# State space mixer: the root of the output norm goes ahead of the gate's second tanh on ScalarE, the sums of squares one matmul ahead of the last projection's end

## The chip, the cores and the metric

One core of a Trainium2 chip. The metric is the time of one execution on the device in microseconds; shown are the median of three runs and one further execution, the profiled one, from which all rows of the trace come.

## The reference, cut to what matters

Two layers run over 512 prompt tokens and 8 sample tokens (520 columns). The change touches the mixer of layer 1, for each of 8 groups of 256 channels:

```python
z, xbc, dt = split_cols(h @ w_in, (C_INNER, C_CONV_DIM, C_HEADS))
...
y, ssm_new = ssd_chunked(xs, dt, ...)
y = y + d_skip.astype(f32)[:, None] * xs.astype(f32)
y = y.reshape(bsz, t_len, C_INNER) * jax.nn.silu(z.astype(f32))
y = rms_norm(y.reshape(bsz, t_len, C_GROUPS, C_INNER // C_GROUPS),
             w_gnorm.reshape(C_GROUPS, C_INNER // C_GROUPS)).reshape(bsz, t_len, C_INNER)
return y.astype(h.dtype) @ w_out, ...
```

So the output of each group is gated by silu(z) and divided by the root of the mean of its squares over the group's 256 channels.

## The kernel before, in words

Everything is fp32 and held with features on partitions and tokens along the free dimension. A block of columns of `h @ w_in` is called a unit: 128 columns, 8 blocks of the contraction, two halves of 260 tokens, so 16 matmuls of 128x260 (`unit`, L538 to L556; the trace records each matmul twice). The two halves of unit n go to PSUM banks 0 and 1 or 2 and 3, by the parity of n. Weights come through a ring of eight slots that SyncE refills when the counter `units_multiplied` says that a unit is done.

Every group needs six units: two of x, one of B, one of C, and two of the gate z. They are software-pipelined by a group: while group g is mixed, the six units of group g+1 are projected. TensorE's program for that is `ssd_mix`: transposes of the convolved B and x (`ssd_tokens`), `project(0)`, the products of C and B (`ssd_cb`), `project(1)` to `project(3)` (with the samples' `sample_y` between the matmuls of the last of them, which first waits for VectorE's stepped sample states), `ssd_intra`, `project(4)`, `ssd_inter`, `project(5)`, and `ssd_norm`, which sums the squares of the group's gated output with a matrix of ones. Groups 1 to 6 run in a hardware loop of three turns with two groups in each; groups 0 and 7 stand outside it. In group 7 nothing is left to project; its steps are parts of the output product (`last_project`, `out_ahead`).

ScalarE, in order, at the end of a group (`mix` in its block, L1387 to L1450): `gate(nxt, 1 - d, 0)` (tanh of the next group's first z unit), the two squares of the gated output, `gate(nxt, 1 - d, 1)` (tanh of the second z unit, after `project(5)`), a root of one element whose only effect is that the table with the root is loaded (L1445), and, once the sums of squares are there, the two halves of the root into `ystd` (L1447, L1449). The next group begins with a copy (`btok`) and exponentials, for which a table is loaded again (L1399).

VectorE (`mix` in its block) finishes a group with the sum of the two squares, then `gate(nxt, 1 - d, 1)`, which turns tanh into silu as soon as ScalarE has the tanh; then the next group: `tabg`, `ssamp`, `sxdt`, `xdt` (from the transposes of x), `normed` of the group before (reciprocal of `ystd` and two products), the first tap sums of the convolution of the group after, and the eight steps of the sample states (L2050), for which GpSimd fetches and decays data after `sxdt`.

All orders are written out by hand; the engines meet at semaphores. TensorE's transposes of x wait for `y_std_low` and `y_std`, since they overwrite the banks from which the root is read.

Of the kernel before, what the change touches and what calls it, by code (L numbers as in the profile page):

```python
# [148 lines left out]
def build(nc, A):  # L149
    ctx = ExitStack()  # L150
    with ctx:
        sems = {}

        def sem(name):
            if name not in sems:
                sems[name] = ctx.enter_context(nc.semaphore(name))
            return sems[name]
# [101 lines left out]
        m = ExitStack()  # L259
# [75 lines left out]
        def lo(n):  # L335
            return B[2 * (n % 2)][:, 0:LO]
# [198 lines left out]
        def _(pe):  # L535
# [17 lines left out]
            def bank_free(n, more=0):  # L553

                if n >= 2:
                    pe.wait_ge(copied[n % 2], turns_before(n) + more)  # L556
# [8 lines left out]
            def normed(r):  # L565

                return lambda k, high: (hn_ready, HN_BEFORE[r] + k + 1 + (0 if r in LATE_ROOT else DC * high))
# [7 lines left out]
            def project():  # L575

                w = at[0]
                if w >= U_OUT0:
                    return
                at[0] += 1  # L580
                n = T_ATT + w if w < U_GLA else T_GLA + w - U_GLA
                if w == U_GLA:
                    gates()
                bank_free(n)
                unit(w, n, w % RING, w // RING + 1, hn,
                     ready=normed(0) if w == 0 else None)

            def gates():

                n = T_GATE  # L590
                bank_free(n)
                pe.wait_ge(late_consts_in, 16 * len(LATE_CONSTS))
                for cols, half in MATMULS:
                    for k in range(DC):
                        x = mm(half(n)[0:RANK], wglow[:, k], hn[:, k, cols], start=k == 0, stop=k == DC - 1)
                x.then_inc(sem("glow_summed"), 1)
# [400 lines left out]
            def ssd_cb(g, d):  # L997

                pe.wait_ge(sem("btok_ready"), g + 1)
                for t in range(NT):  # L1000
                    x = mm(B[6][:, t * P:(t + 1) * P], conv[:, d, 2, t * P:(t + 1) * P],
                           conv[:, d, 3, t * P:(t + 1) * P], start=True, stop=True)
                x.then_inc(sem("cb_ready"), 1)
# [46 lines left out]
            def ssd_norm(g):  # L1050
                pe.wait_ge(sem("ysq_ready"), g + 1)
                for j, cols in enumerate((slice(0, LO), slice(LO, T))):
                    x = mm(B[4 + j][:, 0:cols.stop - cols.start], ones, ysq[:, 0, cols], start=True, stop=True)
                x.then_inc(sem("ysq_summed"), 1)

            def ssd_mix(g, d, project, products=2 * DC):

                if not isinstance(g, int) or g > 0:
                    pe.wait_ge(sem("y_read"), g)
                ssd_tokens(g, d)  # L1060
                project(0)
                ssd_cb(g, d)
                project(1)
                project(2)
                project(3, sample_y(g, d, products))
                ssd_intra(g)
                project(4)
                ssd_inter(g, d)
                project(5)
                ssd_norm(g)  # L1070

            ssd_project(0, 0, ready=normed(2))

# [25 lines left out]
            def out_ahead(j, part, between=None):  # L1099

                n, w = T_OUT1 + j, 2 * j + part
                if part == 0:
                    bank_free(n)
                else:
                    pe.wait_ge(sem("yout_ready"), CG - 1)
                pe.wait_ge(ring_in[w], 16 * (U_SSD // RING + (CG if w < SSD_UNITS else 0) + 1))
                blocks = range(DC if part == 0 else DC - 2)
                for cols, bank in MATMULS:
                    for k in blocks:
                        x = mm(bank(n), ring[:, w, k], yout[:, part * DC + k, cols], start=part == 0 and k == 0,  # L1110
                               stop=part == 1 and k == DC - 3, skip_group_check=True)
                        m = k + len(blocks) * (cols.start > 0)
                        if between is not None and m < 2 * len(blocks) - 1:
                            between(m)
                if w == 0:
                    x.then_inc(units_multiplied, 1)
                elif part == 1:
                    x.then_inc(sem("parts_multiplied"), 1)

            def last_project(step, between=None):  # L1120

                for j, part in (((0, 0),), ((1, 0),), ((0, 1),), ((1, 1),), ((2, 0),), ((2, 1), (3, 0)))[step]:
                    out_ahead(j, part, between)

            ssd_mix(CG - 1, 1, last_project, 2 * (DC - 2))
            out_ahead(3, 1)
# [22 lines left out]
        def _(act):  # L1149
            run = nc.scalar.activation  # L1150
            tally = Tally(act)
            step = sem("act_step")
# [228 lines left out]
            def gate(g, d, i):  # L1381
                n = T_SSD + 4 + i
                act.wait_ge(units_multiplied, g * SSD_UNITS + (U_SSD + 4 + i + 1))
                run(gz[:, d, i, 0:LO], lo(n), ACT.Tanh, scale=0.5).then_inc(cstep, 1)
                run(gz[:, d, i, LO:T], hi(n), ACT.Tanh, scale=0.5).then_inc(sem("z_tanh"), 1)

            def mix(g, d, nxt):  # L1387

                act.wait_ge(sem("ssd_turned"), g + 1)
                if not (isinstance(g, int) and g == 0):  # L1390
                    act.wait_ge(sem("states_kept"), g)
                    act.wait_ge(sem("y_scaled"), g)
                run(flat(btok[:]), B[6][:], ACT.Copy).then_inc(sem("btok_ready"), 1)

                act.wait_ge(sem("ssamp_read"), g + 1)
                act.wait_ge(sem("cums_in"), g * 16 + 16)
                for j in range(CJ):
                    rows = slice(CHD * (j % 2), CHD * (j % 2) + CHD)
                    run(efeat[rows, j // 2, :], flat(seg[:, j])[rows, P:TP], ACT.Exp).then_inc(  # L1399
                        sem("decays_featured"), 1)  # L1400
                act.wait_ge(sem("decays_featured"), g * 4 + 4)

                def bounded(j):

                    for t in range(NT):
                        own = F_CUM + CJ * t + j
                        ins = run(seg[:, j, t], seg[:, j, t], ACT.Relu, scale=-1.0, bias=tabg[:, own:own + 1])
                    ins.then_inc(sem("seg_bounded"), 1)

                heads = (2, 3, 0, 1)  # L1410

                def decays(i):
                    act.wait_ge(sem("seg_bounded"), g * 4 + (i + 1))
                    run(flat(seg[:, heads[i]]), flat(seg[:, heads[i]]), ACT.Exp, scale=-1.0).then_inc(
                        sem("seg_expd"), 1)

                bounded(heads[0])
                if nxt is not None:
                    conv_in(nxt, 0)
                bounded(heads[1])  # L1420
                decays(0)
                if nxt is not None:
                    conv_tanh(nxt, 1 - d, 0)
                decays(1)
                bounded(heads[2])
                if nxt is not None:
                    conv_in(nxt, 1)
                bounded(heads[3])
                decays(2)
                if nxt is not None:  # L1430
                    conv_tanh(nxt, 1 - d, 1)
                decays(3)
                if nxt is not None:
                    conv_in(nxt, 2)
                    conv_tanh(nxt, 1 - d, 2)
                    conv_in(nxt, 3)
                    conv_tanh(nxt, 1 - d, 3)
                    conv_tanh_samples(nxt, 1 - d)
                    gate(nxt, 1 - d, 0)
                act.wait_ge(sem("y_gated"), g + 1)  # L1440
                run(ysq[:, 0], yT[:, 0], ACT.Square).then_inc(mstep, 1)
                run(ysq[:, 1], yT[:, 1], ACT.Square).then_inc(sem("y_squared"), 1)
                if nxt is not None:
                    gate(nxt, 1 - d, 1)
                run(root[:], eps[:, 0:1], ACT.Sqrt).then_inc(mstep, 1)  # L1445
                act.wait_ge(sem("ysq_summed"), g + 1)
                run(ystd[:, 0:LO], B[4][:, 0:LO], ACT.Sqrt, bias=eps[:, 0:1], scale=1.0 / GW).then_inc(  # L1447
                    sem("y_std_low"), 1)
                run(ystd[:, LO:T], B[5][:, 0:HI], ACT.Sqrt, bias=eps[:, 0:1], scale=1.0 / GW).then_inc(  # L1449
                    sem("y_std"), 1)  # L1450

            conv_in(0, 0)
            for j in range(4):
# [865 lines left out]
```

## Time and profile before

| what | value |
|---|---|
| median of 3 runs | 1800.07 us (1799.7 to 1803.81) |
| profiled execution, its own time | 1800.76 us |
| its span in the trace | 1799.0 us |
| mean granted TensorE clock | 0.982 of full speed |
| busy, TensorE / VectorE / ScalarE / GpSimd | 95% / 57% / 22% / 7% |

The span is what the trace covers; the execution's own time lies 1.8 us above it. Times in rows are microseconds from the span's start. An engine's busy share is over the whole span; what a step is worth is read from the waits at its place.

### The profile page before, as it was taken

What the parts mean: (1) busy time and instruction counts of PE and PEld (TensorE: products, weight loads), DVE (VectorE), ACT (ScalarE), POOL (GpSimd) and SP (SyncE); (2) the same over time, 40 slices, a digit from 0 to 9 for tenths busy, and PEclk for the clock granted to TensorE, in tenths of its full rate; (3) what the DMA queues carried; (4) which work ended last, traced back from release to release, by engine and by line L of the source; (5) the groups of instructions that cost most, each with busy time, mean ns of one, the idle gap of its engine ahead of it and who ended that gap; (6) DMA issues with size and microseconds to landing.
All of it is one profiled execution on the core that took longest, in us unless ns stands there. A gap on an engine that the chain in (4) does not pass through costs nothing.

```text
span 1799.0 us, 22733 instructions
## 1 busy us (share of the span) xinstructions
PE 1715.2 (95%) x8378; PEld 1445.0 (80%) x8378; DVE 1019.3 (57%) x1885; ACT 393.3 (22%) x968; POOL 129.4 (7%) x205
## 2 busy tenths in 40 slices
PE   6999999899999999989999999999999999999994
PEld 5776747777888888878888888888888788888883
DVE  4554775565643554545777788787433564445454
ACT  2222012023300221011344324444011320022100
POOL 1000210000000000000111101111000000000001
PEclk9999999899999999998999999999999999999997
DMA  8221531055546654531434333344132332453311
GB/s 276 71 71 58 195 105 61 14 178 196 199 152 257 236 232 181 195 127 55 146 132 156 137 138 105 132 155 175 41 128 95 117 152 82 164 187 118 117 47 48
DMA packets 50257, 244.32 MB, mean 136 GB/s; under 512 B 7624, under 2 KB 10776, under 8 KB 45040
## 3 DMA queue, kind: packets, MB, share of 16 engines
q1 hardware_dynamic: 37392, 123.75, 19.8%
q0 software_dynamic: 12624, 119.21, 17.1%
q8 instruction: 59, 0.97, 0.2%
q14 instruction: 38, 0.31, 0.1%
q10 hardware_dynamic: 144, 0.09, 0.0%
HBM read 227.56 MB, written 82.53 MB: 172 GB/s over the span
## 4 chain that ended last, share of the span: by engine, by line
PE 89%; DVE 7%; issue 1%; DMA 1%; ACT 1%; DVEq 0%; POOL 0%; SPq 0%; ACTq 0%
PE bank L941 43%; PE bank L547 32%; PE bank L1110 3%; PE bank L1014 1%; PE bank L1032 1%; PE bank L1037 1%; PE bank L693 1%; DMA ring<-units 1%; DVE rstd L1492 1%; PE bank L1046 1%; DVE yrstd L2006 1%; PE bank L1080 1%; PE bank L650 1%; DVE ss L2050 0%; PE bank L605 0%
## 5 line engine op out<-in xcount | busy, mean ns | idle before, releaser
L547 PE MATMUL bank<-hn,ring 128*128 128x260 f32 x2304 | 546.8, 391 | 7.0 <-DVE hn L1511 4.9
L547 PEld LDWEIGHTS bank<-hn,ring 128*128 128x128 f32 x2304 | 431.4, 192 | 77.2 <-issue 13.0
L941 PE MATMUL bank<-hid,ring 128*128 128x260 f32 x1024 | 231.0, 382 | 0.0
L941 PEld LDWEIGHTS bank<-hid,ring 128*128 128x128 f32 x1024 | 194.6, 190 | 29.9
L941 PE MATMUL bank<-hid,ssum 128*128 128x260 f32 x768 | 174.2, 382 | 0.0
L941 PEld LDWEIGHTS bank<-hid,ssum 128*128 128x128 f32 x768 | 145.9, 190 | 22.4
L941 PE MATMUL bank<-hn,ring 128*128 128x260 f32 x512 | 125.6, 388 | 1.8 <-DVE hnt L1781 1.8
L941 PE MATMUL bank<-hnt,ring 128*128 128x260 f32 x512 | 123.0, 382 | 0.0
L1801 DVE TENSOR_TENSOR u<-bank,p1c 128x260 f32<-128x260 f32 x48 | 20.6, 429 | 175.5 <-PE bank L941 173.5
L941 PE MATMUL bank<-hnt,ssum 128*128 128x260 f32 x512 | 118.3, 383 | 1.4 <-DVE hid L1810 1.4
L941 PEld LDWEIGHTS bank<-hn,ring 128*128 128x128 f32 x512 | 99.0, 193 | 17.9 <-DVE hnt L1781 2.2
L941 PEld LDWEIGHTS bank<-hnt,ssum 128*128 128x128 f32 x512 | 97.5, 191 | 16.9 <-DVE hid L1810 1.8
L941 PEld LDWEIGHTS bank<-hnt,ring 128*128 128x128 f32 x512 | 97.3, 190 | 14.9
L1317 ACT ACTIVATE hid<-hid 128x260 f32<-128x260 f32 x96 | 40.3, 420 | 253.8 <-DVE hid L1807 175.4
L1806 DVE TENSOR_TENSOR u<-bank,u 128x260 f32<-128x260 f32 x48 | 20.6, 429 | 122.5 <-PE bank L941 122.4
L1968 DVE SCALAR_TENSOR_TENSOR conv<-xe,pg,conv 128x512 f32<-128x512 f32 x96 | 72.2, 752 | 3.4
L1329 ACT ACTIVATE p1c<-bank 128x260 f32<-128x260 f32 x48 | 18.5, 385 | 251.8 <-PE bank L941 251.8
L547 PE MATMUL bank<-mixT,ring 128*128 128x260 f32 x224 | 56.1, 410 | 6.2 <-DVE h L1753 6.2
L941 PE MATMUL bank<-hn,ssum 128*128 128x260 f32 x256 | 61.5, 383 | 0.2
L1767 DVE TENSOR_TENSOR ssum<-ring 128x512 f32<-128x512 f32 x64 | 44.3, 692 | 28.9 <-DMA ring<-units 26.9
L547 PEld LDWEIGHTS bank<-mixT,ring 128*128 128x128 f32 x224 | 44.8, 203 | 17.0 <-DVE h L1753 8.0
L547 PE MATMUL bank<-yout,ring 128*128 128x260 f32 x256 | 56.3, 382 | 0.0
(353 smaller groups left out, 2060.4 us busy)
## 6 DMA issues: line engine op xcount, KB each, us to landing
ring<-units SPq DMA_DIRECT2D x224, 512.0 KB, 4.3
seg<-cums POOLq DMA_DIRECT2D x8, 1024.0 KB, 4.6
ss<-ssm POOLq DMA_DIRECT2D x8, 1024.0 KB, 7.7
xb<-sxs POOLq DMA_DIRECT2D x8, 1024.0 KB, 4.8
out_ssm<-ss POOLq DMA_DIRECT2D x8, 1024.0 KB, 5.9
out_win_k<-cache_k POOLq DMA_DIRECT2D x8, 1022.0 KB, 8.8
out_win_v<-cache_v POOLq DMA_DIRECT2D x8, 1022.0 KB, 6.3
gath<-cache_k POOLq DMA_DIRECT2D x12, 256.0 KB, 6.5
```

Of the source, the lines that this page charges most:

```text
L547: x = mm(half(n), ring[:, s, k], src[:, first + k, cols], start=start and k == blocks[0], stop=last and k == blocks[-1])
L650: x = mm(B[MIXED][AD * e:AD * e + AD, kt * P:TP], vtok[:, kt, AD * e:AD * e + AD], pt[:, e, PT_AT[kt]:PT_AT[kt] + TP - kt * P], start=kt = ...
L693: x = mm(B[5][rows, :], spt[:, i, b, :], slot[n % SLOTS][:, i], start=False, stop=b % (NB // 2) == NB // 2 - 1 and i == NBR - 1, skip_grou ...
L941: x = mm(bank[:, 0:LO], weight(m, w, q % (DC // 2)), operand(m, q), start=q == 0 and m not in (2, 3), stop=q == every - 1, skip_group_chec ...
L1014: x = mm(B[6][:, n:n + 1], flat(ss0[:, b, 2 * i:2 * i + 2, :]), conv[:, d, 3, TP + b:TP + b + 1], start=True, stop=True, skip_group_check= ...
L1110: x = mm(bank(n), ring[:, w, k], yout[:, part * DC + k, cols], start=part == 0 and k == 0, stop=part == 1 and k == DC - 3, skip_group_chec ...
L1317: ins = run(out, src, ACT.Relu)
L1329: run(p1c[:], B[4][:, 0:LO], ACT.Copy).then_inc(sem("p1_copied"), 1)
L1767: first = tick(V.tensor_tensor(ssum[:, s, 0], a21, a22, ALU.add), "vec_step")
L1801: do(V.tensor_tensor(u2[:], B[5][:, 0:LO], p1c[:], ALU.add), "banks_read")
L1806: do(V.tensor_tensor(u3[:], B[7][:, 0:LO], u2[:], ALU.add), "banks_read")
L1968: cdo(V.scalar_tensor_tensor(out, xe[:, j, tap:tap + TP], pg[:, d, 4 * j + tap:4 * j + tap + 1], out, ALU.mult, ALU.add), "taps_done" if t ...
```

## The change

It moves two things. On TensorE, `ssd_norm` of a group no longer follows `project(5)` but is issued inside it, ahead of its last matmul (`unit` calls `between(m)` after matmul m, counted from 0, and `products - 2` is 14 of 16). In group 7, where `products` is 12, it comes after matmul 10 of the part `(3, 0)` of `out_ahead`, and the hook is kept from `(2, 1)`. On ScalarE, the loading root and the two real roots go ahead of `gate(nxt, 1 - d, 1)`.

```diff
@@ ssd_mix
-                project(5)
-                ssd_norm(g)
+                project(5, lambda m: ssd_norm(g) if m == products - 2 else None)
@@ last_project
-                    out_ahead(j, part, between)
+                    out_ahead(j, part, between if part == 0 or step != 5 else None)
@@ mix (ScalarE)
                 run(ysq[:, 1], yT[:, 1], ACT.Square).then_inc(sem("y_squared"), 1)
-                if nxt is not None:
-                    gate(nxt, 1 - d, 1)
                 run(root[:], eps[:, 0:1], ACT.Sqrt).then_inc(mstep, 1)
...
                     sem("y_std"), 1)
+                if nxt is not None:
+                    gate(nxt, 1 - d, 1)
```

TensorE at the end of a group in the loop (`bank<-hn,ring` is a unit's matmul, `bank<-conv,st` is `ssd_inter`, `bank<-turns,normc` is the sum of squares):

```order
 L1046 MATMUL bank<-conv,st 128x128 x6
-L547 MATMUL bank<-hn,ring 128x260 x16
+L547 MATMUL bank<-hn,ring 128x260 x15
 L1053 MATMUL bank<-turns,normc 128x260 x2
+L547 MATMUL bank<-hn,ring 128x260
```

One matmul of the last unit now stands behind the two of the sum.

TensorE in group 7, from `ssd_inter` to the last parts of the output product:

```order
 L1046 MATMUL bank<-conv,st 128x128 x6
-L1110 MATMUL bank<-yout,ring 128x260 x28
+L1109 MATMUL bank<-yout,ring 128x260 x23
 L1053 MATMUL bank<-turns,normc 128x260 x2
-L1110 MATMUL bank<-yout,ring 128x260 x12
-L1133 MATMUL bank<-yout,ring 128x260 x16
+L1109 MATMUL bank<-yout,ring 128x260 x17
+L1132 MATMUL bank<-yout,ring 128x260 x16
```

The sum is issued five matmuls earlier than it was, and those five follow it.

ScalarE at the end of the loop's second group and the start of the next one, before (`turns<-yT` are the squares, `gz<-bank` the gate's tanh, `efeat<-seg` the first exponentials):

```order
L1442 ACTIVATE turns<-yT 128x520
L1383 REGISTER_ALU
L1384 ACTIVATE gz<-bank 128x260
L1385 ACTIVATE gz<-bank 128x260
L1445 ACT_TABLE_LOAD
L1445 ACTIVATE root<-normc 128x1
L1447 ACTIVATE ystd<-bank,normc 128x260
L1449 ACTIVATE ystd<-bank,normc 128x260
```

and with the change:

```order
L1441 ACTIVATE turns<-yT 128x520
L1442 ACT_TABLE_LOAD
L1442 ACTIVATE root<-normc 128x1
L1444 ACTIVATE ystd<-bank,normc 128x260
L1446 ACTIVATE ystd<-bank,normc 128x260
L1382 REGISTER_ALU
L1383 ACT_TABLE_LOAD
L1383 ACTIVATE gz<-bank 128x260
L1384 ACTIVATE gz<-bank 128x260
```

The table load that stood ahead of `efeat` now stands ahead of the gate's tanh; the number of loads is the same.

## Rows read from the trace of the kernel before

**Rows 1.** The page: its chain that ended last, shares of the span by engine.

```profile
PE 89%; DVE 7%; issue 1%; DMA 1%; ACT 1%; DVEq 0%; POOL 0%; SPq 0%; ACTq 0%
```

**Rows 2.** Waits of TensorE, 840 to 1320 us: total, times, longest.

```profile
PE bank L993 <- ACT ystd L1447: 7.7, 7, 1.1
```

**Rows 3.** Timeline around the end of group 1: start, duration, engine, line; idle before, releaser.

```profile
959.46 7.18 PE L547 MATMUL bank<-hn,ring 128*128 128x260 f32 x32
...
964.19 0.62 ACT L1442 ACTIVATE turns<-yT 128x520 f32<-128x520 f32 x1
964.84 0.70 DVE L2118 TENSOR_TENSOR turns<-turns 128x520 f32<-128x520 f32 x1 [0.44 <-ACT turns L1442]
...
966.47 1.04 PE L1053 MATMUL bank<-turns,normc 128*128 128x260 f32 x4
966.67 0.39 ACT L1384 ACTIVATE gz<-bank 128x260 f32<-128x260 f32 x1 [1.86 <-PE bank L547]
966.96 0.38 ACT L1385 ACTIVATE gz<-bank 128x260 f32<-128x260 f32 x1
...
967.36 1.28 ACT L1445 ACT_TABLE_LOAD   x1
...
967.78 0.42 DVE L1999 SCALAR_TENSOR_TENSOR gz<-gz,bank 128x260 f32<-128x260 f32 x1
...
968.76 0.46 ACT L1447 ACTIVATE ystd<-bank,normc 128x260 f32<-128x260 f32 x1
...
969.12 0.47 ACT L1449 ACTIVATE ystd<-bank,normc 128x260 f32<-128x260 f32 x1
...
969.28 1.10 PE L993 MATMUL bank<-ident,conv 128*128 128x128 f32 x8 [1.11 <-ACT ystd L1447]
```

**Rows 4.** Timeline of group 2: sample states stepped, first sample product inside project(3).

```profile
985.12 4.13 DVE L2050 SCALAR_TENSOR_TENSOR ss<-xb,conv,ss 128x256 f32<-128x256 f32 x8
...
992.58 0.28 PE L1014 MATMUL bank<-conv,ss 128*128 128x1 f32 x2
```

**Rows 5.** Timeline of group 3, the first after a turn of the loop, to the next project(5).

```profile
1014.90 7.18 PE L547 MATMUL bank<-hn,ring 128*128 128x260 f32 x32
...
1023.23 0.42 DVE L1999 SCALAR_TENSOR_TENSOR gz<-gz,bank 128x260 f32<-128x260 f32 x1
...
1027.52 0.21 DVE L2029 COPY tabg<-tab 128x100 f32 x1 [3.87 <-issue]
...
1043.84 4.22 DVE L2050 SCALAR_TENSOR_TENSOR ss<-xb,conv,ss 128x256 f32<-128x256 f32 x8
...
1048.11 0.70 PE L547 MATMUL bank<-hn,ring 128*128 128x260 f32 x2 [0.36 <-DVE ss L2050]
...
1071.30 7.18 PE L547 MATMUL bank<-hn,ring 128*128 128x260 f32 x32
```

**Rows 6.** Timeline of VectorE, the other turn of the loop (start of group 5).

```profile
1139.55 0.21 DVE L2029 COPY tabg<-tab 128x100 f32 x1 [4.08 <-issue]
```

**Rows 7.** DMA queues, 1023 to 1028 us: packets, MB, share.

```profile
q14 instruction: 2, 0.02, 1.0%
```

**Rows 8.** Timeline of TensorE and VectorE, group 7 and after it.

```profile
1262.70 4.13 DVE L2050 SCALAR_TENSOR_TENSOR ss<-xb,conv,ss 128x256 f32<-128x256 f32 x8
...
1270.29 0.28 PE L1014 MATMUL bank<-conv,ss 128*128 128x1 f32 x2
...
1303.13 1.04 PE L1053 MATMUL bank<-turns,normc 128*128 128x260 f32 x4
...
1311.09 7.25 PE L1133 MATMUL bank<-yout,ring 128*128 128x260 f32 x32 [1.66 <-DVE h L1753]
```

**Rows 9.** Timeline of TensorE at a norm of the second MLP.

```profile
1427.15 2.10 PE L562 MATMUL bank<-rstd,normc 128*128 128x260 f32 x4 [3.61 <-DVE rstd L1492]
```

**Rows 10.** Busy time by stretch: PE, PEld, DVE, ACT, POOL, then PEclk, DMA share, GB/s.

```profile
1426.80:1430.20 3.40, 3.05 (x7) 2.48 (x8) 0.29 (x1) 0.00 (x0) 0.00 (x0) 0.50 0.27 108
436.90:443.60 6.70, 5.72 (x13) 4.55 (x14) 0.82 (x2) 0.11 (x1) 0.00 (x0) 0.50 0.99 410
```

## The prediction

> **What bounds the kernel now.** I read the page first: the chain that ended last is TensorE for 89% of the span [rows 1], so an edit is worth what it takes from, or adds to, TensorE's gaps. The waits of TensorE over the mixer of layer 1 come next. Their largest entry is the one that this change aims at: the transposes of x at the start of a group wait for ScalarE's root, 7 times, 7.7 us in all, 1.1 each [rows 2]. The timeline of one such place shows why [rows 3]. `project(5)` starts at 959.46. The squares are summed by 965.54, the matmuls of the sum run from 966.47 to 967.51, and meanwhile ScalarE takes the second tanh (966.67 to 967.34) and only then loads the root's table (967.36, 1.28 us). The root comes at 968.76, and TensorE goes on at 969.28 after 1.11 us of idling.
>
> The other place to look at is VectorE. It waits for the same second tanh before it may close the group (its last product ends at 968.20) and begin the next. How late it can be is seen where TensorE next needs it, at the stepped sample states ahead of `project(3)`. In an ordinary group these are ready at 989.25, and the first sample product, one matmul into `project(3)`, runs at 992.58 [rows 4]: nearly 3 us of slack. After a turn of the loop it is otherwise. VectorE's first instruction of the new turn starts 3.87 us after its last one of the old turn, waiting for nothing that the profile shows, and 4.08 us at the other turn [rows 5, 6]. In that stretch two packets of an instruction queue land [rows 7], so I take it for the fetch of the loop's code. There the slack is used up: TensorE waits 0.36 us for the states [rows 5]. So of the 7 boundaries with a wait, 2 are turns of the loop (groups 3 and 5 begin), 4 are ordinary (1, 2, 4, 6), and one leads to group 7.
>
> **TensorE's order.** No work is added. The 16 matmuls of `project(5)` take 7.18 us, 0.45 each, so the sum starts 0.45 us earlier: at 966.02 instead of 966.47, and ends at 967.06. Its input is there at 965.54, so this holds, with about 0.3 us to spare. The last matmul ends where the sum ended; the two other sets of transposes follow unchanged.
>
> **ScalarE's order.** The squares end at 964.81 [rows 3]. The load of 1.28 then runs under `project(5)`, is over by 966.1, and costs nothing. The roots start at 967.09 and take 0.83 (968.76 to 969.59 in the rows), so the first half is done at 967.6. The transposes of x could start at 968.17, where they would have started without the wait: **1.11 us gained** per boundary, if nothing else is late. Now the tanh needs its table back. The load runs from 967.94 to 969.22, the tanh pair takes 0.67 and ends at 969.91, against 967.34: **2.57 us later**. The load ahead of the exponentials is gone, so ScalarE itself loses nothing after that.
>
> **VectorE, the price.** Its last product of the group ends at 970.77 instead of 968.20, and everything queued behind it starts 2.57 us later.
>
> Ordinary boundaries. The next group starts on VectorE at about 970.87, 0.1 after that product. What then follows I take from the group after a turn, where VectorE already starts late and sets the pace: from its first instruction (1027.52) to the next `project(5)` (1071.30) it is 43.78 us [rows 5]. That puts the next `project(5)` at 1014.65; it was at 1014.90 [rows 3, 5]. So of 1.11 only 0.25 stays; with the other turn a little less. I take 0.2 a boundary, 0.8 for four; the bounds are 0 and 1.11.
>
> The boundary to group 7. No taps of a next group are computed there, and the slack at the sample states is larger: 1266.83 against a first product at 1270.29 [rows 8]. I take 1.0 (bounds 0.3 and 1.11).
>
> Turns of the loop. The fetch starts only when the branch is reached, behind the delayed product, so I put the whole 2.57 on the stepped states: 1048.06 [rows 5] becomes 1050.63. TensorE already waited there, so each turn costs 2.57 more than before, and the 1.11 gained ahead of it only lengthens the wait. Two turns: **5.1 us lost**; the bounds are a gain of 0.2 (the fetch hidden, as an ordinary boundary) and a loss of 3.9 each (2.57 and one more load of 1.28).
>
> The Trainium skill, page "Runtime: NRT & Kernel Launch", section "Instruction fetch mechanics", says that a taken branch to code outside the two pages held makes the engine wait for the fetch of the target; the rows of the two turns agree, with 3.87 and 4.08 us. By that rule the delay is passed on in full; without it the turns would gain 0.2 each.
>
> **TensorE's clock.** At a turn TensorE would now be ready at 1048.11 - 0.36 - 1.11 = 1046.64 and wait until 1050.63: 4.0 us. The trace has gaps like that elsewhere: after 3.61 us without work at a norm [rows 9] the granted clock shows 0.50, the 1.2 GHz level, for a stretch of 3.4 us [rows 10], and four records of the same 128x260 product take 2.10 us there instead of 1.04 [rows 3, 9]. At another norm the 0.50 stretch is 6.7 us long [rows 10]. A stretch of 3.4 at half speed costs 1.7; some 0.3 of that falls into waits for VectorE that this group has anyway (the 0.36 shows their size). I take 1.4 a turn, **2.8 us lost** (bounds 0 and 3.3 a turn).
>
> **Group 7's sum.** It moves by five matmuls, 2.2 us. The root's chain ends earlier by as much, and TensorE's wait of 1.66 at L1133 [rows 8] goes: **1.7 gained** (bounds 1.0 and 1.7). Late next would be the residual sum of the part that TensorE itself has just ended; it is off by less than one step.
>
> **The sum.** -0.8 - 1.0 + 5.1 + 2.8 - 1.7 = +4.4 us. It is made against the profiled execution (1800.76, 0.7 above the median, its span 1799.0); I put it on the median: 1800.07 + 4.4 = **1804.5 us**. About 0.3%, 5.4 us, can be told from no change, so that is hardly on the side of no change.
>
> **Rivals.** (1) VectorE's lateness never reaches TensorE: the fetch overlaps with the wait for the tanh, and the work after it catches up. Then 7 x 1.1 and 1.7 are gained, 9.4 us: 1790.7 (1789.5 to 1794). For it speak the 3 us of slack in ordinary groups; against it, that TensorE already waits at both turns. Chance 0.09.
>
> (2) The fetch is hidden, but VectorE's chain bounds every group as computed: six boundaries at 0.2, with 1.0 and 1.7 besides, the turns' 0.2 each among them: -3.9, 1796.2. That the fetch's time seems to begin at VectorE's own last product speaks against it. Chance 0.12.
>
> (3) Slower: the second load cannot start right behind the roots but waits until they have drained, so that the tanh comes later still. If that is one more 1.28, it passes from the edge of the slack straight to TensorE: the ordinary boundaries turn from -0.2 to +1.1 (4.3 in all), the last to about zero, the turns cost 5.2 each with the clock, and 1.7 is gained: +13, 1813. It decides from about 0.3 us of delay on. Against it: the load at 967.36 starts 0.02 after the tanh pair's end at 967.34 [rows 3]. Chance 0.08.
>
> The Trainium skill, page "ScalarE: Activation LUTs", section "What ACT_TABLE_LOAD costs", gives 1.28 us for the load and 1.38 for a drain at every switch; by that rule the third rival would come out near 1814. The trace shows the first figure and no drain.
>
> **How the numbers follow.** My case has 0.71. In it the clock may stay up (1801.7) or fall for longer, so it spans 1800.5 to 1808.5, and 0.32 of its 0.71 lies above 1805.5. Faster by over 0.3% (below 1794.7): nearly all of rival 1 and a little of 2, 0.10. Slower: 0.32 and rival 3 with its 0.08, 0.40. The rest, 0.50, is no change that can be told. The range is 1796.0 to 1808.5: it takes in the second rival and leaves out the first and third.
>
> **What would show it.** Right: the waits of the x transposes on `ystd` gone or nearly; the load ahead of L1383 and VectorE's last product 2.5 us later; TensorE waiting for L2050 in ordinary groups too, and about 4 us at the two turns, with a granted clock of 0.50 behind them; no wait at the first product after group 7. Wrong: waits on L2050 no longer than now at the turns (then it is faster), or a gap between the roots and the load (then slower).

## The result, and the profile after

The changed kernel takes 1815.99 us (median of 18 runs, 1806.06 to 1832.4), the kernel before 1802.48 (18 runs, 1797.16 to 1815.34). The ratio is 1.007, with a 95% interval from 1.0047 to 1.0093: slower by 0.5 to 0.9%. The forecast was 1804.5 with a range up to 1808.5, no change or a little slower. The profiled execution took 1810.98 us, its span is 1809.2, 10.2 above that of the kernel before.

Lines of the changed kernel's file stand one above those of the kernel before. First TensorE's waits from 840 to 1330 us (total, times, longest), which answer to [rows 2]:

```profile
PE bank L547 <- DVE ss L2049: 7.4, 4, 3.3
PE bank L985 <- ACT tab L1469: 1.7, 1, 1.7
```

Besides the row of [rows 2] and the setup, the kernel before has in this stretch:

```profile
PE bank L1133 <- DVE h L1753: 1.7, 1, 1.7
PE bank L547 <- DVE ss L2050: 1.1, 2, 0.7
```

The 7.7 us for the root are gone, and so is the wait of 1.66 behind group 7 [rows 8]. In their place stands the wait ahead of `project(3)` for VectorE's stepped states: 7.4 us at four places, where it was 1.1 at two. The other row of the changed kernel is the one-time setup ahead of group 0, 1.7 us in both. In sum TensorE's waits fall by 3.1 us, from 12.2 to 9.1.

The timeline at the end of group 1, against [rows 3]:

```profile
966.54 1.04 PE L1053 MATMUL bank<-turns,normc 128*128 128x260 f32 x4
...
967.61 0.48 ACT L1444 ACTIVATE ystd<-bank,normc 128x260 f32<-128x260 f32 x1 [0.79 <-PE bank L1053]
...
967.99 0.47 ACT L1446 ACTIVATE ystd<-bank,normc 128x260 f32<-128x260 f32 x1
...
968.48 1.28 ACT L1383 ACT_TABLE_LOAD   x1
968.51 1.04 PE L993 MATMUL bank<-ident,conv 128*128 128x128 f32 x8
...
970.06 0.38 ACT L1384 ACTIVATE gz<-bank 128x260 f32<-128x260 f32 x1
...
970.88 0.42 DVE L1998 SCALAR_TENSOR_TENSOR gz<-gz,bank 128x260 f32<-128x260 f32 x1
971.22 0.21 DVE L2028 COPY tabg<-tab 128x100 f32 x1
```

The order is as forecast: sum, root, transposes of x without a wait, then the table's reload and the tanh. Measured from the sum's start (which now stands 0.45 earlier in `project(5)`), VectorE's second gate product ends at 4.76 us; it was 1.73 [rows 3]. Less the 0.45 that is 2.58 later, against the 2.57 forecast. The load starts 0.02 behind the second root (967.99 + 0.47): no drain shows.

The turn of the loop into group 3 and the other turn, against [rows 5, 6]; rows of VectorE and TensorE:

```profile
1014.95 6.74 PE L547 MATMUL bank<-hn,ring 128*128 128x260 f32 x30
...
1021.52 1.04 PE L1053 MATMUL bank<-turns,normc 128*128 128x260 f32 x4
...
1025.87 0.42 DVE L1998 SCALAR_TENSOR_TENSOR gz<-gz,bank 128x260 f32<-128x260 f32 x1
...
1029.09 0.21 DVE L2028 COPY tabg<-tab 128x100 f32 x1 [2.80 <-issue]
...
1045.40 4.22 DVE L2049 SCALAR_TENSOR_TENSOR ss<-xb,conv,ss 128x256 f32<-128x256 f32 x8
...
1049.67 1.23 PE L547 MATMUL bank<-hn,ring 128*128 128x260 f32 x2 [3.21 <-DVE ss L2049]
...
1070.66 2.83 PE L1032 MATMUL bank<-seg,xdt 128*64 128x128 f32 x32
...
1172.96 0.71 PE L547 MATMUL bank<-hn,ring 128*128 128x260 f32 x2 [3.33 <-DVE ss L2049]
...
1183.74 2.28 PE L1032 MATMUL bank<-seg,xdt 128*64 128x128 f32 x32
```

TensorE's gap is there at both turns, 3.2 and 3.3 us, where the kernel before had 0.36 and 0.72. What follows differs. From the first matmul of `project(3)` to the products of seg it is 10.78 us at the second turn and 20.99 at the first, for the same instructions. The busy time by stretch tells why (PE, PEld, DVE, ACT, POOL, then the granted clock, the DMA share and GB/s):

```profile
1048.60:1052.00 3.40, 2.33 (x7) 1.94 (x8) 3.21 (x6) 0.00 (x0) 0.00 (x0) 0.50 0.23 93
...
1064.00:1068.00 4.00, 4.00 (x14) 3.42 (x14) 0.00 (x0) 0.00 (x0) 0.00 (x0) 0.50 0.00 0
1068.00:1072.50 4.50, 4.50 (x26) 3.64 (x28) 1.73 (x4) 0.73 (x3) 0.60 (x1) 0.50 0.35 142
1072.50:1076.00 3.50, 3.50 (x30) 3.04 (x27) 3.03 (x8) 0.86 (x2) 0.00 (x0) 1.00 0.88 267
1173.00:1176.50 3.50, 3.50 (x21) 3.21 (x22) 3.36 (x5) 0.00 (x0) 0.00 (x0) 1.00 0.00 0
```

At the first turn the clock fell to 1.2 GHz in the gap and stayed there for 23.9 us, through the whole of `project(3)` with the one-column sample products between its matmuls and into the products of seg; at the second turn it stayed up, behind a gap no shorter and with the same instructions after it. That one stretch costs 10.2 us up to the products of seg (20.99 less 10.78) and some 0.6 more in them (2.83 against 2.28): 10.8, about the whole difference of the spans. That the two are about equal is chance, since TensorE also waits 3.1 us less. The half-clock time of the whole span, estimated from the granted clocks (0.974 and 0.982), is about 94 us against 65, so some 5 us of it besides this stretch were added outside the mixer, where the change does nothing.

The runs point the same way without a trace. The mean granted clock of the changed kernel's 18 runs lies between 0.963 (at 1832.4 us) and 0.977 (at 1806.06). In the experiments below, the runs of the kernel before lie between 0.978 and 0.986, nearly all at 0.980 or more; the four at 0.978 took 1808.7 to 1809.1 us, which is more than the changed kernel at 0.977. So at the same clock the changed kernel is a little the faster one: a straight line through its 18 pairs of clock and time, carried on to 0.982, gives 1797.6 us, an estimate, where the kernel before took 1800.76 at that clock.

### The profile page after: what moved, and what is told of

Read it like the earlier page. It is cut to its first block, busy times and chain, and to the rows that moved or that the text cites. A ratio compares the mean times of both kernels' runs of the same rounds, so it can differ in the third digit from the quotient of the medians.

```text
span 1809.2 us, 22733 instructions
## 1 busy us (share of the span) xinstructions
PE 1728.3 (96%) x8378; PEld 1454.4 (80%) x8378; DVE 1021.2 (56%) x1885; ACT 393.7 (22%) x968; POOL 129.1 (7%) x205
## 4 chain that ended last, share of the span: by engine, by line
PE 84%; DVE 10%; issue 2%; DMA 1%; ACT 1%; DVEq 0%; SPq 0%; POOL 0%; ACTq 0%
PE bank L941 42%; PE bank L547 28%; PE bank L1109 3%; DVE ss L2049 1%; DVE yrstd L2005 1%; PE bank L1014 1%; DVE yout L2007 1%; PE bank L1032 1%; PE bank L693 1%; PE bank L1037 1%; DVE conv L1967 1%; DMA ring<-units 1%; PE bank L1046 1%; PE bank L1079 1%; PE bank L650 1%
## 5 line engine op out<-in xcount | busy, mean ns | idle before, releaser
L547 PE MATMUL bank<-hn,ring 128*128 128x260 f32 x2304 | 557.5, 395 | 13.4 <-DVE ss L2049 7.4
L941 PE MATMUL bank<-hn,ring 128*128 128x260 f32 x512 | 126.7, 390 | 1.8 <-DVE hnt L1780 1.8
L1014 PEld LDWEIGHTS bank<-conv,ss 128*128 128x128 f32 x256 | 51.4, 208 | 8.8
```

The source lines that it names most:

```text
L547: x = mm(half(n), ring[:, s, k], src[:, first + k, cols], start=start and k == blocks[0], stop=last and k == blocks[-1])
L941: x = mm(bank[:, 0:LO], weight(m, w, q % (DC // 2)), operand(m, q), start=q == 0 and m not in (2, 3), stop=q == every - 1, skip_group_chec ...
L1014: x = mm(B[6][:, n:n + 1], flat(ss0[:, b, 2 * i:2 * i + 2, :]), conv[:, d, 3, TP + b:TP + b + 1], start=True, stop=True, skip_group_check= ...
```

## The experiments

Theory A: the gaps at the two turns make the clock fall, and it stays down because of what TensorE does next. Theory B: the early sum, or VectorE's lateness by itself, costs the time. All ratios are against the kernel before, run beside it on the same chip.

### Each half of the change alone

```diff
 e1_sum_early_only: the changed kernel, with ScalarE's old order
+                if nxt is not None:
+                    gate(nxt, 1 - d, 1)
                 run(root[:], eps[:, 0:1], ACT.Sqrt).then_inc(mstep, 1)
...
-                if nxt is not None:
-                    gate(nxt, 1 - d, 1)
 e2_root_first_only: the changed kernel, with TensorE's old order
-                project(5, lambda m: ssd_norm(g) if m == products - 2 else None)
+                project(5)
+                ssd_norm(g)
...
```

> Only TensorE's half of the change: the sums of squares ahead of the last matmul of project(5), ScalarE's order as before. Theory A (the loss is the clock: gaps of 3.2 us ahead of project(3) at the two turns of the loop, after which the granted clock stays at 0.5 through project(3)): VectorE is late by under 1 us, so no gap over 1.5 us at the turns and no half-clock stretch in the mixer; the tanh, still ahead of the root, starts some 0.9 us later, so the wait of the x transposes grows from 1.1 to about 1.8; group 7 gains 1.7. About +3 us. Theory B (the early sum itself delays TensorE or the ring): +10 us or more, with waits of 2 us or more at the x transposes.

Measured: 1813.56 us, ratio 1.0088 (1.0058 to 1.0117). The wait at the x transposes grew to 2.0 us, a little more than the 1.8 expected, but +3 us became +13.6, which is where the expectation had put theory B. TensorE's waits, its row at the end of group 1, and the clock by stretch:

```profile
PE bank L993 <- ACT ystd L1446: 13.9, 7, 2.0
```

```profile
974.47 1.59 PE L993 MATMUL bank<-ident,conv 128*128 128x128 f32 x8 [1.98 <-ACT ystd L1446]
```

```profile
969.00:972.00 3.00, 3.00 (x16) 2.57 (x16) 0.70 (x1) 0.26 (x2) 0.00 (x0) 1.00 0.09 37
974.90:978.30 3.40, 3.40 (x13) 2.92 (x11) 2.06 (x3) 3.30 (x6) 1.51 (x3) 0.50 0.02 2
978.50:982.00 3.50, 3.50 (x18) 3.03 (x17) 3.31 (x2) 1.52 (x5) 2.90 (x2) 1.00 0.71 276
```

The expectation that no half-clock stretch would show in the mixer fell: behind the gap of 1.98 us stands a stretch of 3.4 us at 1.2 GHz, and in this execution behind all seven such gaps. The gap of 1.11 in the same place has none in the kernel before. So +6.2 us of waiting (13.9 less 7.7) and up to 1.7 us for each of seven stretches, less 1.7 behind group 7 and 1.1 at the turns, make up to 15.3, against 13.6 at the median. With ScalarE's old order the early sum thus does cost time by itself, as theory B has it. In the changed kernel this part cannot act, since there the x transposes don't wait. No stretch is longer than 3.4 here; plain matmuls follow.

> Only ScalarE's half: the roots ahead of the second tanh, the sums of squares behind project(5) as before. Theory A: the wait of the x transposes goes all the same (root low ready at about 0.1 us from where it is needed), VectorE is another 0.4 us later than in the changed kernel, the gaps at the two turns are 3.2 to 3.7 us, and the clock falls there in most executions: +8 to +20 us, with wide scatter between rounds. Theory B (the early sum is the culprit): faster than before by 3 to 7 us.

Measured: 1823.03 us, ratio 1.0141 (1.0126 to 1.0156): in theory A's direction and past its upper end. The root alone takes the wait of the x transposes away, so the early sum isn't needed for that; VectorE is later by another 0.44, and the clock fell at both turns of the profiled execution. Waits of TensorE, then the two stretches, and what follows the second:

```profile
PE bank L547 <- DVE ss L2050: 9.2, 6, 3.5
```

```profile
1055.20:1075.60 20.40, 20.40 (x82) 17.32 (x82) 10.67 (x17) 3.12 (x9) 0.60 (x1) 0.50 0.13 45
1178.10:1184.90 6.80, 6.80 (x24) 5.74 (x22) 5.36 (x9) 1.94 (x6) 0.00 (x0) 0.50 0.00 0
1185.00:1190.00 5.00, 5.00 (x34) 4.59 (x33) 2.59 (x4) 0.35 (x1) 0.00 (x0) 1.00 0.00 0
```

```profile
1188.81 0.28 PE L1014 MATMUL bank<-conv,ss 128*128 128x1 f32 x2
```

The first stretch lasts 20.5 us, the second 6.8. At the second turn the clock is back up while sample products still stand between the matmuls of `project(3)`, so these products do not always hold it down.

### The gap filled with work, and the sample products moved

```diff
 e8_filler: in groups 1, 3 and 5, ahead of project(3, sample_y(...))
...
+                for cols, half in MATMULS:
+                    for _ in range(4):
+                        mm(half(n), ring[:, j, 0], hn[:, 0, cols], start=True, stop=True)
...
 e7_samples_behind
-                project(3, sample_y(g, d, products))
+                some = sample_y(g, d, products)
+                project(3)
+                for m in range(products - 1):
+                    some(m)
```

> The changed kernel, with eight unneeded 128x260 matmuls (3.6 us) on TensorE just ahead of the wait for the stepped states, in the first group of each turn of the loop (groups 1, 3, 5). They fill the gap with work and change no wait of another engine. Theory A: no half-clock stretch at the turns; -4 for the waits saved, +0.4 at each of the two turns, +2.5 to 3.5 in group 1, where the gap was short: 1798 to 1802, 10 us below the changed kernel. Theory that VectorE's lateness costs by itself: 1816 or more, since the fillers only add work.

Measured: 1800.18 us, ratio 0.9996 (0.9983 to 1.0008), where theory A put it. TensorE does more work than in the changed kernel, and the ratio is 0.7% lower, some 13 us. Its rows at the first turn, and the clock there and at the second:

```profile
1050.03 3.67 PE L1080 MATMUL bank<-hn,ring 128*128 128x260 f32 x16
1053.54 0.60 PE L547 MATMUL bank<-hn,ring 128*128 128x260 f32 x2
```

```profile
1053.00:1063.00 10.00, 10.00 (x61) 9.10 (x60) 8.33 (x13) 2.39 (x6) 0.00 (x0) 1.00 0.02 10
1166.00:1176.00 10.00, 10.00 (x64) 9.13 (x63) 8.24 (x13) 2.39 (x6) 0.00 (x0) 1.00 0.00 0
```

VectorE is as late as before: `project(3)` begins 28.3 us after the start of the sum of squares (at 1025.26 here, a row not shown), against 28.2 in the changed kernel (1049.67 less 1021.52). But TensorE's gap is filled, and the clock stays up. VectorE's lateness by itself therefore doesn't cost the 13 us; the idle TensorE does. This is the run that decides between A and B.

> The changed kernel, with the sixteen one-column sample products behind project(3) instead of between its matmuls; the wait for the stepped states stays ahead of project(3), so the gaps at the turns stay near 3.2 us. Theory A, with the part that the interleaved one-column products keep the clock down: where the clock falls, it is back within 7 us instead of 24, and the time is -4 (waits saved) plus 2 to 4 for two short stretches: 1797 to 1803, near the kernel before. If the length of the stretch has nothing to do with the interleaving, stretches of 20 us and more remain and the time stays near +13. If the loss is the waiting itself: +13 too, but without the stretch.

Measured: 1819.71 us, ratio 1.0107 (1.0091 to 1.0123). Half of the expectation holds. At the first turn the gap is 3.03 us and the clock falls, but with plain matmuls behind it is back after 3.4 us; at the second, behind a gap of 3.23, after 6.8. The time, however, went up, from a cause that was not expected. In six of the eight groups the clock falls while the sixteen sample products run in one piece, or right behind them; in three of the six (groups 0, 6 and 7) TensorE has not waited before. In group 0, then at the two turns:

```profile
890.60 4.79 PE L1014 MATMUL bank<-conv,ss 128*128 128x1 f32 x32
...
1059.91 8.97 PE L547 MATMUL bank<-hn,ring 128*128 128x260 f32 x32 [3.03 <-DVE ss L2052]
```

```profile
892.80:899.60 6.80, 6.80 (x47) 6.36 (x48) 3.90 (x7) 0.23 (x1) 0.60 (x1) 0.50 0.50 202
...
1060.10:1063.50 3.40, 3.40 (x9) 2.60 (x9) 3.26 (x5) 0.00 (x0) 0.00 (x0) 0.50 0.01 2
1063.60:1069.00 5.40, 5.40 (x29) 4.70 (x27) 4.10 (x6) 2.42 (x7) 0.00 (x0) 1.00 0.00 0
1172.80:1179.50 6.70, 5.94 (x14) 4.69 (x15) 5.35 (x9) 1.76 (x5) 0.00 (x0) 0.50 0.06 24
```

Stretches of over 20 us were seen only where these products stand between the matmuls: 23.9 in the changed kernel and 20.5 in e2, at two of four such turns, while the other two had none and 6.8. Without them the turns had 3.4 and 6.8 here, and 3.4 twice in e4 below. That the products lengthen a stretch is suggested by this, not shown; what decides the length, and whether the clock falls at all, stays open, and with it the second half of theory A.

```diff
 e4_samples_late: sample_y begins at the eighth matmul of project(3)
-                pe.wait_ge(sem("cbm_ready"), g + 1)
-                pe.wait_ge(sem("ssm_stepped"), g * 2 + 2)
...
+                    if m < first:
+                        return
+                    if m == first:
+                        pe.wait_ge(sem("cbm_ready"), g + 1)
+                        pe.wait_ge(sem("ssm_stepped"), g * 2 + 2)
...
```

> The changed kernel, with the sample products and the wait for the stepped states only in the second half of project(3), two behind each matmul. It gives VectorE 3 us more there. Theory A, with VectorE's chain as the pace: the gap moves on to the products of seg behind project(3) (L1032) at the turns, 2 to 3 us, where plain matmuls follow, so that half-clock stretches are short: 1796 to 1802. If the gap ahead of project(3) was all there was: 1792 to 1795.

Measured: 1801.44 us, ratio 1.0 (0.9984 to 1.0016). The gap moved on as expected, to the products of seg, with a short stretch behind it:

```profile
1060.62 3.49 PE L1037 MATMUL bank<-seg,xdt 128*64 128x128 f32 x32 [2.50 <-DVE seg L2077]
```

```profile
1060.10:1063.50 3.40, 2.88 (x26) 2.56 (x28) 3.05 (x6) 0.10 (x2) 0.00 (x0) 0.51 0.93 357
1063.60:1068.00 4.40, 4.40 (x28) 3.76 (x25) 3.86 (x10) 0.86 (x2) 0.00 (x0) 1.00 0.00 0
```

At the second turn it is the same, 2.51 us and a stretch of 3.4. TensorE stands still at another place, and for less long (2.5 us against 3.2 and 3.3); together that is worth some 13 us. Which of the two does it was not tried.

### VectorE's lateness taken away

```diff
 e3_vector_unrolled (and c3_before_unrolled, on the kernel before)
-            with dve.Fori(0, (CG - 2) // 2) as i:
+            for i in range((CG - 2) // 2):
 e5_gate_behind_xdt (and c5_before_gate_behind_xdt, on the kernel before)
                 if prev is not None:
+                    gate(g, d, 1)
                     normed(prev, 1 - d)
...
-                if nxt is not None:
-                    gate(nxt, 1 - d, 1)
                 mix_tally.end()
```

> The changed kernel with VectorE's loop over groups 1 to 6 written out, so that no code is fetched at a branch back; nothing else is moved. Theory A: the 2.8 us without a releaser ahead of VectorE's first instruction at the two turns go, the gaps ahead of project(3) shrink to the 0.5 us or less of ordinary groups, no half-clock stretch in the mixer: 1795 to 1798, 3 to 5 us below the kernel before. Theory that the lateness of the tanh alone is the loss: the time stays 10 us or more above it.

Measured: 1789.88 us, ratio 0.9934 (0.9914 to 0.9955), better than expected. The rows of VectorE at what was the first turn:

```profile
1026.69 0.42 DVE L1998 SCALAR_TENSOR_TENSOR gz<-gz,bank 128x260 f32<-128x260 f32 x1
1027.03 0.20 DVE L2028 COPY tabg<-tab 128x100 f32<-128x100 f32 x1
```

The 2.8 us without a releaser are gone. Of TensorE's waits in the mixer only the setup ahead of group 0 is left:

```profile
PE bank L985 <- ACT tab L1469: 1.7, 1, 1.7
```

The tanh is as late as in the changed kernel, so its lateness alone is not the loss. The waits of the kernel before that are gone (7.7 for the root, 1.7 and 1.1) come to 10.5 us, and the median lies 10.7 below that of the kernel before, so they account for the time. The edit changes something else as well: VectorE's chain from `tabg` to the last stepped state is 19.76 us instead of 20.53, perhaps because the loop's register instructions are gone; that was not tried by itself. The Trainium skill, page "Runtime: NRT & Kernel Launch", section "Instruction fetch mechanics", lets a branch wait where its target is not in the pages held; the vanished wait agrees.

> The kernel before with VectorE's loop written out, the control of the changed kernel with the same edit. Theory A (the change gains where no code is fetched at a turn): the 1.1 us for the root stay at 7 places, the two late turns are mended (0.9 each): 1797 to 1799, 8 us above the changed kernel with the loop written out. If writing out the loop were the whole gain of that run: 1790 to 1792.

Measured: 1800.63 us, ratio 0.9995 (0.9974 to 1.0016), 1.6 us above the range expected. Writing out the loop alone gains nothing that can be told; with the change it is worth 0.7% below the kernel before, 1.4% below the changed kernel.

> The changed kernel, but VectorE takes the second gate product behind the next group's xdt instead of at the end of its own group, so that neither the branch of the loop nor the first steps of the group wait for the late tanh. Theory A: VectorE starts each group earlier than in the kernel before, the fetch at the turns runs while it would wait anyway, TensorE waits neither for the root nor for the stepped states: 7 x 1.1 + 1.7 + about 0.9 at each turn saved, 1788 to 1791. If the fetch cannot overlap: 1793 to 1796.

Measured: 1786.44 us, ratio 0.9933 (0.9911 to 0.9955), 1.6 us below the range expected. Rows of VectorE and TensorE at the first turn, and the instruction queue from 1015.3 to 1018.6 us (packets, MB, share):

```profile
1014.60 0.70 DVE L2118 TENSOR_TENSOR turns<-turns 128x520 f32<-128x520 f32 x1 [0.44 <-ACT turns L1441]
1018.66 0.21 DVE L2028 COPY tabg<-tab 128x100 f32 x1 [3.36 <-PE bank L987]
...
1021.35 0.42 DVE L1996 SCALAR_TENSOR_TENSOR gz<-gz,bank 128x260 f32<-128x260 f32 x1
```

```profile
1017.77 1.04 PE L993 MATMUL bank<-ident,conv 128*128 128x128 f32 x8
```

```profile
q14 instruction: 1, 0.01, 0.8%
```

VectorE now reaches the branch behind the squares' sum. A packet of an instruction queue falls into its wait of 3.36 us, in which it has nothing else to do; whose packet it is, the row does not tell. VectorE starts the group 0.9 us behind the start of the x transposes; in the changed kernel it was 5.6 (1029.09 against 1023.49). TensorE waits for neither root nor states; the setup's row is again the only one. This version beats both kernels.

> The kernel before with the same move of VectorE's gate product alone. Theory A: the x transposes still wait 1.1 us for the root at 7 places, and only the two late turns are mended (about 0.9 each): 1797 to 1799. If the move alone were the gain of the run beside it: 1792 or less.

Measured: 1799.80 us, ratio 0.9985 (0.9969 to 1.0001): 0.8 us above the range expected. Its waits for the root are those of the kernel before:

```profile
PE bank L993 <- ACT ystd L1447: 7.7, 7, 1.1
```

So the gain is the change's, and the move of the gate product is what makes it reach the end.

> The changed kernel with both repairs: the gate product behind xdt and VectorE's loop written out. Each alone took TensorE's waits away, so together they should add nothing: 1784 to 1788. If VectorE's register instructions still set the pace somewhere (the products of seg), 2 to 3 us less than with the gate product alone.

Measured: 1788.54 us, ratio 0.9934 (0.9913 to 0.9955). Both repairs together add nothing to either, as expected; the time is 0.5 us above the range.

## Why the prediction was wrong

**Right: the two moves themselves.** The sum 0.45 earlier, the load hidden under `project(5)`, no wait of the x transposes, the second tanh 2.58 us later instead of the 2.57 forecast, group 7's wait of 1.66 gone.

**Right: where the price is paid.** VectorE late, TensorE waiting for L2050 (now L2049) at the two turns.

**Mis-sized, too high: the turns' delay.** "I put the whole 2.57 on the stepped states" failed. From the start of `project(5)` VectorE's first instruction of group 3 came at 12.62 us [rows 5] and comes at 14.14 (1029.09 less 1014.95): 1.52 later, and 1.3 at the other turn. The wait without a releaser shrank from 3.87 to 2.80 us, so part of the fetch seems to overlap with the wait for the tanh after all. The packets of the instruction queue fit that: the first one behind the start of VectorE's last product lies 0.8 us behind it (at 1026.7), where it was 2.1 before (1025.3). TensorE's gap was 3.2 and 3.3, not 4.0. (The 0.36 us that the forecast took for both turns was 0.72 at the second.)

**Mis-sized, too low: the ordinary boundaries.** 0.2 us each was forecast; the sum of squares at the end of group 2 followed that of group 1 at 55.0 us (1021.52 less 966.54) instead of the 55.44 between two starts of `project(5)` [rows 3, 5]: 0.46 gained. Over the four it was 2.8 us (about 0.45 twice and 0.93 twice) instead of 0.8. Both errors made the forecast too slow, by some 4 us together. Without the clock it had +1.6 us, and TensorE's waits fell by 3.1.

**The step that failed: the clock.** "A stretch of 3.4 at half speed costs 1.7 ... I take 1.4 a turn, 2.8 us lost (bounds 0 and 3.3 a turn)." The gap was rightly taken to make the clock fall, but the length of the stretch was read from other places ([rows 10], 3.4 and 6.7 us), where plain matmuls follow. At the turn the sample products stand between the matmuls, and the stretch lasted 23.9 us: 10.8 us for one turn, three times the upper bound of 3.3. Why it lasted so long stays open: e2 has the same products behind its second gap and was back at full clock after 6.8 us. In the profiled execution it happened at one turn of two. By the estimate of 1797.6 us at the clock of the kernel before, the clock takes some 18 us of the median's 1815.99. In the 18 runs the mean clock spreads from 0.963 to 0.977 and the times over 26 us, so how often and how long it happens seems to vary by execution; the distribution at each turn was not traced. With the gap filled (e8) the loss is gone although VectorE is as late, and with the gap gone (e3, e5) as well: TensorE's idling is its cause.

**The rivals.** The first (no lateness reaches TensorE, 1790.7) did not occur in the changed kernel, but its time is nearly that of the runs that took the lateness away, 1789.9 and 1786.4. The second had the fetch hidden; it is partly hidden. The third named a drain between roots and load; none shows, and that its 1813 was near the result is luck.

## What to carry to other kernels

A late step on an engine off the critical path is not priced by TensorE's gap alone: here 3.3 us of idling cost nothing more at one turn, and 3.2 us cost 10.8 more at the other, with the same instructions behind. Before a wait is moved, ask whether its new place leaves TensorE idle, and do not take the length of a half-clock stretch elsewhere as the upper bound for it: behind gaps of 2.0 to 3.5 us in these traces it was anything from nothing to 23.9 us. Where an engine has a branch to take, let it reach the branch before its next long wait, so that a fetch and the wait can overlap: this, with the same change, made 1.007 into 0.993.

## What the runs showed of the hardware that was not expected

A gap of 1.98 us was followed by 1.2 GHz at all seven boundaries of one execution (e1), one of 1.11 in the same place at none (the kernel before). A gap of 3.33 us was followed by none once (the changed kernel's second turn). Sixteen one-column products in a row (4.79 us, e7) had the clock fall to 1.2 GHz 2.2 us after their start, without any gap ahead. In the changed kernel TensorE's rows are busy for 4.00 of 4.00 us from 1064 to 1068 while the granted clock stays at 0.50. And useless matmuls in a gap (e8) took the changed kernel from 1.007 to 0.9996.
